# Moving the first tile's forget-gate series and gate-weight low part to GpSimd, with ten matmuls on zeros at the start of TensorE

**Trace summary.** How to read it: one execution, slowest core, us unless ns; L and a number is a source line. 1 busy time by engine, 2 the same in 40 slices (tenths; PEclk the granted TensorE clock), 3 DMA queues, 4 the chain that set the end, 5 groups by cost and what they waited for, 6 DMA issues and landing times.

```text
span 632.1 us, 10649 instructions; the slowest of 8 cores (630.1 to 632.1 us)
## 1 busy us (share of the span) xinstructions
PE 602.6 (95%) x3903; PEld 538.0 (85%) x3903; DVE 474.9 (75%) x1079; ACT 353.8 (56%) x657; POOL 18.1 (3%) x42
## 2 busy tenths in 40 slices
PE   3989978999999999999999999999899999999996
PEld 3979967998999989989989979877788888888884
DVE  4699797697695877876977989889975656665564
ACT  5679457366374583573652976675455444455432
POOL 3001000000000000000000000000000000000000
PEclk9999998999999999999999999999999999999999
DMA  8954022111210210210025212387566665666621
GB/s 213 327 188 134 3 68 67 45 50 44 67 69 1 68 68 1 68 68 1 2 59 176 75 61 72 120 244 226 144 202 194 199 200 174 183 182 196 195 72 67
DMA packets 18635, 72.54 MB, mean 115 GB/s; under 512 B 2580, under 2 KB 2580, under 8 KB 16536
## 3 DMA queue, kind: packets, MB, share of 16 engines
q1 hardware_dynamic: 18584, 71.87, 36.5%
HBM read 70.81 MB, written 1.05 MB: 114 GB/s over the span
## 4 chain that ended last, share of the span: by engine, by line
PE 78%; DVE 12%; DMA 4%; issue 2%; ACT 2%; SPq 1%; DVEq 0%; ACTq 0%
PE ps L466 57%; PE ps L778 9%; PE ps L779 4%; PE ps L585 2%; DMA wv_raw<-w_in 2%; PE ps L656 2%; DMA wx_raw<-w_in 2%; PE ps L642 1%; DVE xc L1418 1%; DVE wo_lo L1368 1%; DVE qc L1593 1%; DVE kc L1418 1%; DVE wg_lo L1368 1%; ACT on_junk L1164 1%; PE ps L572 0%
## 5 line engine op out<-in xcount | busy, mean ns | idle before, releaser
L778 PE MATMUL ps<-v_hl,up_hi 128*128 128x512 f32 x240 | 85.7, 397 | 0.0
L1226 ACT ACTIVATE up_hi<-late_raw 128x1024 fp32r<-128x1024 f32 x32 | 34.0, 1061 | 71.0 <-PE ps L466 68.7
L779 PE MATMUL ps<-v_hl,up_lo 128*128 128x256 f32 x240 | 67.3, 280 | 0.0
L466 PE MATMUL ps<-x_hi,wx_hi 128*128 128x256 f32 x224 | 64.0, 286 | 0.0
L466 PE MATMUL ps<-x_hi,wk_hi 128*128 128x256 f32 x224 | 63.0, 281 | 0.0
L466 PE MATMUL ps<-x_lo,wx_hi 128*128 128x256 f32 x224 | 62.9, 281 | 0.0
L466 PE MATMUL ps<-x_lo,wk_hi 128*128 128x256 f32 x224 | 62.9, 281 | 0.0
L466 PE MATMUL ps<-x_hi,wx_lo 128*128 128x256 f32 x224 | 62.7, 280 | 0.0
L466 PE MATMUL ps<-x_hi,wk_lo 128*128 128x256 f32 x224 | 62.6, 280 | 0.0
L1773 DVE TENSOR_TENSOR ff_lo<-ff_sq,ff_hi 128x256 fp32r<-128x256 f32 x32 | 13.6, 425 | 56.3 <-ACT ff_hi L1248 56.1
L466 PE MATMUL ps<-wv_hi,x_hi 128*128 128x512 f32 x128 | 52.3, 409 | 2.1 <-DVE xbuf L1401 2.1
(11 more groups left out here) (322 smaller groups left out, 1683.5 us busy)
## 6 DMA issues: line engine op xcount, KB each, us to landing
late_raw<-w_up SPq DMA_DIRECT2D x32, 512.0 KB, 3.7
late_raw<-w_down SPq DMA_DIRECT2D x32, 512.0 KB, 4.8
x_tok<-xt SPq DMA_DIRECT2D x8, 1024.0 KB, 6.8
x_raw<-xw SPq DMA_DIRECT2D x7, 1040.0 KB, 6.3
late_raw<-w_in SPq DMA_DIRECT2D x9, 512.0 KB, 3.6
late_raw<-w_out SPq DMA_DIRECT2D x8, 512.0 KB, 4.3
wx_raw<-w_in SPq DMA_DIRECT2D x4, 512.0 KB, 9.6
wk_raw<-w_in SPq DMA_DIRECT2D x4, 512.0 KB, 10.9
```

The source lines that it names most:

```text
L466: ins = nc.tensor.matmul(out_, w, x, start=(start and z == 0), stop=(stop and z == len(pairs) - 1))
L778: nc.tensor.matmul(bank, up_hi[f % RING][:, c, :], v_hl[:, c, :], start=(c == 0), stop=False)
L779: ins = nc.tensor.matmul(bank[:, 0:TS], up_lo[f % RING][:, c, :], v_hl[:, c, 0:TS], start=False, stop=(c == KT - 1))
L1226: nc.scalar.activation(up_hi[f % RING][:], raw_slot(i)[:].rearrange("p (k n) -> p k n", n=P), ACT.Copy).then_inc(sem("up_high"), 1)
```

**Old kernel.**

| what | value |
|---|---|
| time, median of 3 | 634.34 us |
| profiled execution: its time, span of its slowest core | 633.97 us, 632.1 us |
| busy in the span: TensorE, VectorE, ScalarE, GpSimd | 95%, 75%, 56%, 3% |
| share of the chain that ended last: PE, DVE, DMA | 78%, 12%, 4% |
| the GpSimd series for the decay rates (`decay_rates`, 21 operations on 128x4) | 4.96 to 12.56 us |
| VectorE, `forget_gates(0)`, 17 operations on 128x8 | 43.98 to 47.07 us |
| VectorE, `convolve(0, 2)` taking its bank | 40.13 to 40.82 us |
| GpSimd, `xc_hi` for pair 1 (128x512) | 49.50 to 51.23 us |

**Reference program.**

```python
proj = jnp.einsum("bsd,de->bse", u, w_in)
rg_x, rg_gate, ml_q, ml_k, ml_v, ml_o, ml_i, ml_f = jnp.split(proj, idx, axis=-1)
...
r = jax.nn.sigmoid(jnp.einsum("bsgi,gij->bsgj", xb, gate_r_w) + gate_r_b)
i = jax.nn.sigmoid(jnp.einsum("bsgi,gij->bsgj", xb, gate_i_w) + gate_i_b)
log_a = -RG_C * r * jax.nn.softplus(-lam)
...
log_i = ml_i + ml_igate_b
log_f = jax.nn.log_sigmoid(ml_f + ml_fgate_b)
h_ml = mlstm_chunkwise(q, k, v, log_i, log_f)
```

**Patch.** The low part of the gate weights (`gate_lo`) is computed on GpSimd instead of VectorE. The forget gates of tile 0 are computed on GpSimd too, between its two `high_of_xc` copies of that tile, and VectorE makes only the inverse that the series starts with (two operations, behind `convolve(0, 2)`). Waits on `lf_made` are added for tile 1 on ScalarE and VectorE. The state is cleared first on VectorE, and TensorE then runs ten matmuls of 128x256 on it into the bank `sm`, whose content nothing reads, ahead of its first real work.

```diff
+                def first_forget_gates():
+                    pool.wait_ge(sem("z_inverse"), 2)
+                    log1p(*(z[:, gate_cols] for z in (log_z, log_s, log_t, log_o)))
+                    link(nc.gpsimd.tensor_scalar(lf[:], gs[:, :, NG:], 0.0, None, ALU.min))
+                    link(nc.gpsimd.tensor_tensor(lf[:], lf[:], log_o[:, gate_cols].rearrange("p (c h) -> p c h", c=NCH), ALU.subtract))
+                    nc.gpsimd.tensor_scalar(lf[:], lf[:], valid[:, 0, 0:1], None, ALU.mult).then_inc(sem("lf_made"), 1)
+
                 decay_rates()
                 pool.wait_ge(sem("gate_w_in"), 16)
                 nc.gpsimd.tensor_copy(gate_hi[:], gate_raw[:]).then_inc(sem("gate_w_split"), 1)
+                pool.wait_ge(sem("gate_w_split"), 1)
+                nc.gpsimd.tensor_tensor(gate_lo[:], gate_raw[:], gate_hi[:].bitcast(F32), ALU.subtract).then_inc(sem("gate_w_split"), 1)
+                pool.wait_ge(sem("valid_in"), 32)
                 for t in range(NT):
                     high_of_xc(t, 0)
+                    if t == 0:
+                        first_forget_gates()
                     high_of_xc(t, 1)
...
+                pe.wait_ge(sem("state_clear"), 1)
+                zeros = state[:].rearrange("p h e -> p (h e)")
+                for _ in range(10):
+                    nc.tensor.matmul(sm[:, 0:TS], zeros[:, 0:P], zeros[:, P:P + TS], start=True, stop=True)
                 first_features(0, "x")
...
                 def gate_exp(t):
                     act.wait_ge(sem("fa_made"), t + 1)
+                    if t == 1:
+                        act.wait_ge(sem("lf_made"), 1)
...
                 def gate_values(t):
 
                     dve.wait_ge(sem("gate_tr"), t + 1)
+                    if t == 1:
+                        dve.wait_ge(sem("lf_made"), 1)
...
-                def inverse_of_z(cols):
+                def inverse_of_z(cols, made):
 
-                    dve.wait_ge(sem("lam_exp"), 1)
+                    dve.wait_ge(sem(made), 1)
...
+                nc.vector.memset(state[:], 0.0).then_inc(sem("state_clear"), 1)
                 nc.vector.memset(eps_col[:], EPS).then_inc(sem("eps_made"), 1)
                 link(nc.vector.memset(xbuf[:, :, :, TS:], 0.0))
-                link(nc.vector.memset(state[:], 0.0))
+                dve.wait_ge(sem("state_clear"), 1)
...
-                inverse_of_z(lam_cols)
+                inverse_of_z(lam_cols, "lam_exp")
...
                 gate_values(0)
-                dve.wait_ge(sem("gate_w_split"), 1)
-                nc.vector.tensor_tensor(gate_lo[:], gate_raw[:], gate_hi[:].bitcast(F32), ALU.subtract).then_inc(sem("gate_w_split"), 1)
                 taps(0, 0)
                 convolve(0, 1)
                 low_of(8)
                 convolve(0, 2)
+                inverse_of_z(gate_cols, "fz_made")
                 low_of(9)
                 low_of_xc(0, 0)
                 low_of(10)
-                forget_gates(0)
                 taps(0, 1)
```

**Outcome.** About level: a run takes 0.32% more time than it did.

The changed kernel takes 636.86 us (median of 6, 636.10 at the lowest) against 634.33 us before (median of 6): a ratio of 1.0032, 95% interval 1.0019 to 1.0045. Run again on another chip it gave 1.0024 (1.0015 to 1.0034). It is slower, and the time lies above the predicted range. Medians here are over all executions; the ratios leave out those in which a die was disturbed, which is why a median and a ratio can differ a little.

What follows compares the result with a forecast made beforehand. VectorE's release of the v projection at 40.92 us was taken as the wall, with TensorE gapless for over 30 us afterwards. Restart -0.4 and `lf` wait about +0.3 made -0.1: 634.2 us, range 633.3 to 635.7.

Steps and rivals of the forecast that it cites:

- no change: Whole kernel: time within 0.2% of the kernel before, chance 0.70; faster by over 0.2% had 0.08, slower 0.22.
- The zeros bring the fast rate forward: Kernel start: matmuls on zeros keep TensorE busy while it waits for weights until 10.4 us; x and k work ends 1.4 us earlier.
- The restart at 40.92 us: Start of the v projection: TensorE, after 2.12 us of idling, is released by VectorE's `convolve(0, 2)`, itself held by ScalarE's first taps.
- taking `gate_lo` off VectorE: Before the v projection: VectorE's taps begin after the first of ScalarE's two operations; worth about 0.4 us, not 1.2.
- Ending sooner only lengthens this idle time: Gap before the v projection: x and k work ending about 1.4 us earlier gains nothing, as VectorE sets the restart.
- the term of 0.3 us: At `decay_sums`, about 50.4 us when shifted: waiting for `lf` from GpSimd, estimated ready between 50 and 51, costs about +0.3 us.
- The strongest way to be slower: GpSimd advances only at ends of VectorE operations; `lf` ready near 53, TensorE stalls over 2 us: 636.3 us.

**Why the prediction was wrong.**

The forecast was 634.2 us and "no change"; the kernel took 636.86 us (median). The ratio to the kernel before was 1.0032: 0.32% more (0.19 to 0.45%), or 2.0 us.

**The main cause.** Between the k and the v projection of the first tile TensorE has nothing to do until VectorE has emptied a bank at 40 us. The change makes TensorE reach this wait 1.45 us earlier (36.47 against 37.92 us, mean of the cores), while the wait ends only 0.33 us earlier. The idle time grows from 2.35 to 3.49 us, and in five of eight cores instead of two the granted clock is at its lower level, 1.2 GHz, for part of the work behind it: in the slowest core the clock of 41 to 47 us is 0.55 instead of 1.00, and the stretch to the first matmuls that read `lf` (the decay sums) takes 12.58 us where a core at the full rate takes 9.87. The time of the kernel is that of its slowest core. In the profiled executions this core starts the stretch 0.52 us earlier than the slowest core before and needs 2.71 us more for it, so it is 2.19 us late at the end of the stretch; its span is 1.9 us longer and the execution 2.13 us (636.10 against 633.97). What comes after the stretch takes 579.6 to 581.3 us in the cores of both, so nothing later made the difference. That the longer idle time is the cause is shown by filling it: with six matmuls on zeros put into this gap and all else of the change kept, no core lost anything and the ratio to the kernel before was 0.9994 (0.9984 to 1.0003); on another chip, with three, which leave an idle time as long as before (2.22 us), it was 1.0001 (0.9989 to 1.0012), beside 1.0024 (1.0015 to 1.0034) for the unaltered change on the same chip.

**Point by point.**

- *The zeros bring the fast rate forward, and the x and k work ends about 1.4 us earlier.* Right in mechanism, and the k work did end 1.45 us earlier. Not all of that is the zeros': with the zeros alone it ended 1.06 us earlier, and with the rest of the change but no zeros 0.55 us (mean of the cores, one execution each).
- *The restart at 40.92 us is held by VectorE, whose first taps wait for ScalarE; taking `gate_lo` off VectorE is worth about 0.4 us.* The restart did come 0.33 us earlier on average over the cores, but that this is the worth of `gate_lo` is not shown. With the ten early zeros alone and `gate_lo` left on VectorE the restart came 0.49 us earlier. And in the changed kernel the mechanism was another one: in seven of eight cores a VectorE copy lasted until `gate_lo` on GpSimd had ended (2.38 us instead of 0.16), and VectorE ran without a gap from it to the taking of the bank. In the slowest core its first taps began at 34.90 us, about half a microsecond behind the end of the first of ScalarE's two operations (the two take 33.79 to 34.88 us). That the size came out was luck.
- *"Ending sooner only lengthens this idle time."* This is the step that failed. It took idle time off the critical path to be free. It counted the start of the next stretch and put nothing for the rate at which that stretch would run; in the slowest core this missing term measured 2.71 us. And yet the same forecast used the slow rate after idling at the start of the kernel. The evidence lay in the trace of before, but in other cores than the one that was read: cores 4 and 7, with idle times of 2.93 and 2.61 us, took 11.4 us to the decay sums instead of 9.87. The Trainium skill, "TensorE: Matmul & The Clock Gate", section "HAM oscillation — how this bites in real kernels", describes waits between bursts of matmuls after which the next burst starts at the low clock. The traces here agree in part: the slowest core ran at 0.55 of the clock in 41 to 47 us, behind 3.70 us of waiting, and 14 of the 25 slow cores of all runs were slow from the restart or the matmul after it on; the other 11 ran their first matmuls at the full rate and fell 0.5 to 1.6 us later.
- *`lf` from GpSimd is ready between 50 and 51 us and costs about 0.3 us of waiting.* It was ready at 49.87 us in the slowest core (48.29 to 50.04 in the eight), and no core waited: the term of 0.3 us measured nothing. In the three cores that kept the full rate it was there 0.4 us before it was asked for, so the margin was thin; the 3.1 us of the slowest core come from TensorE being late. Single operations did take 0.5 to 0.6 us beside VectorE work, as assumed, but only the first five and two later ones; the others took 0.2 to 0.35.
- *The strongest way to be slower: GpSimd starved by VectorE.* The wrong mechanism. It gave 636.3 us, near what came, for a reason that did not happen, so that its number came close was luck.

**What stays open.** How the loss divides between the two parts of the change. The zeros alone gave 1.0007 (0.9998 to 1.0016) and the moves to GpSimd alone 1.0009 (0.9999 to 1.0019). In the one profiled execution of each, both have a longer idle time (2.92 and 2.67 us) and more slow cores (six and four), but neither difference in time is clear of no difference. How much of the longer wait comes from the copy on VectorE that GpSimd's `gate_lo` held up was not measured apart. It seems to be the large losses that set the time: an execution of the changed kernel in which six cores lost 1.5 us, and none of them more, took 634.42 us; how often a core loses 2.7 us was not counted, as one execution of each run has a trace. Nor is it shown why one core falls after 2.4 us and another does not after 3.6.

**What to carry to other kernels.**

Idle time of TensorE off the critical path was not free here: when work ahead of a fixed wait gets faster, read the granted clock and the spacing of the matmuls behind that wait, and read them in every core, since the slowest sets the time. In this kernel, work that only keeps TensorE busy paid in the gap just ahead of the long stretch and not at the start: four matmuls there made the kernel before 0.19% faster (ratio 0.9981, 0.9969 to 0.9993), while ten at the start did not (1.0007, 0.9998 to 1.0016).

**What the runs showed of the hardware.**

- **The clock after an idle time differs from core to core.** Over eight kernels and 64 cores, none of the 30 with an idle time under 2.3 us at this point lost anything, and 25 of the 34 above it did, by 1.3 to 2.7 us. With 3.58 us one core ran on at full rate; with 2.37 us another did not. The Trainium skill, "TensorE: Matmul & The Clock Gate", in "Part 1: The HAM clock gate (the "warmup" mystery)", says that the number of slow matmuls at the start of one kernel varies from run to run. Behind this gap the traces show the same kind of spread: losses of 0, 1.3 to 1.5 and 2.7 us between the cores of one execution, and 2.7 us in one execution but 1.5 us in another for core 3 of the changed kernel, on two chips.
- **A PE that is 100% busy can be at half rate, and a granted clock of 1.00 can be missing a slow stretch.** At the start of the kernel before, 28 matmuls of 256 columns take 6.1 us, 0.21 us each from start to start, and the profile's clock there is 1.00. Behind the gap 512 columns take 0.43 us, the same rate, and the clock is 0.55. The spacing of the starts was the surer sign. Core 6 before the change, at the start:

```profile
11.01 0.41 PE L530 MATMUL ps<-x_hi,wx_lo 128*128 128x256 f32 x1
11.22 0.41 PE L530 MATMUL ps<-x_hi,wx_hi 128*128 128x256 f32 x1
```

- **A long GpSimd operation held up a short VectorE one.** `gate_lo` took 1.22 us on VectorE and 2.73 on GpSimd, and while it ran on GpSimd a VectorE copy of 128x8 took 2.38 us instead of 0.16:

```profile
30.65 2.38 DVE L1415 COPY xbuf<-xbuf 128x8 f32<-128x8 f32 x1
33.06 0.69 DVE L1419 TENSOR_TENSOR xbuf<-ps,rstd_bc 128x512 f32<-128x512 f32 x1
...
33.79 1.09 ACT L974 ACTIVATE xc<-xbuf,par 128x256 f32<-128x256 f32 x2 [0.41 <-DVE xbuf L1419]
...
34.90 2.46 DVE L1436 SCALAR_TENSOR_TENSOR xc<-xbuf,par,xc 128x256 f32<-128x256 f32 x6
...
39.61 0.69 DVE L1419 TENSOR_TENSOR xbuf<-ps,rstd_bc 128x512 f32<-128x512 f32 x1
```

  This was not slack: ScalarE waited 0.41 us for VectorE before the first taps, and VectorE had no gap from the copy to the operation at 39.61 us, which frees the bank that TensorE waits for. The Trainium skill, "SBUF — State Buffer", section "SBUF: two separate sides", says that the port pair that VectorE and GpSimd share is an exclusive lock held for a whole instruction; the copy that ends with GpSimd's operation (33.03 and 33.00 us) agrees with that.
